# Layer norm: mean and scale on VectorE, gain and offset on GpSimd

## What was changed

For the 30 row blocks of tiles 0 to 6 and the first two of tile 7, VectorE now does (z + negative mean) * scale with two per-row scalars; GpSimd then multiplies by `lng` and adds `lnb`, in place, two full-width passes. The sample rows' block and the last two blocks of tile 7 stay as they were. The store and the reuse of the statistics buffer wait for the last pass on either engine.

```diff
--- before.py
+++ after.py
@@ -477,6 +477,7 @@
     m_xr = [tally("x_in%d" % i, 16) for i in range(5)]
     m_rstd = tally("ln_rstd")
     m_af = tally("ln_affine")
+    m_ab = tally("ln_weights_applied")
     m_y = [tally("y_out%d" % i, 16) for i in range(5)]
 
 
@@ -493,6 +494,10 @@
     def ended(i):
 
         return STEPS[i] if 0 <= i < NST and STEPS[i]["last"] else None
+
+    def on_pool(u):
+
+        return u[2] < 7 or u[2] == 7 and u[3] < 4
 
     def setkey(st):
         return (st["kind"], st["j"], st["r"] if st["kind"] == "d16" else st["T"], st["H"])
@@ -678,7 +683,11 @@
                 for o in range(3):
                     m_rstd.add((u, o))
                 m_af.add((u, 0))
-                m_af.add((u, 1))
+                if on_pool(u):
+                    m_ab.add((u, 0))
+                    m_ab.add((u, 1))
+                else:
+                    m_af.add((u, 1))
         st = ended(i)
         if st:
             k = setkey(st)
@@ -697,6 +706,13 @@
                 m_lr.add((k, 1))
         for w in pieces(i):
             count_piece(w)
+    def wait_out(e, u):
+
+        if on_pool(u):
+            e.wait_ge(m_ab.sem, m_ab.at[(u, 1)])
+        else:
+            e.wait_ge(m_af.sem, m_af.at[(u, 1)])
+
     def rows(u):
 
         return NS if u[2] == 8 else 128
@@ -1258,8 +1274,8 @@
             if not hh:
                 e.wait_ge(m_xr[obuf[o]].sem, m_xr[obuf[o]].at[o])
             hsl = slice(hh * 512, (hh + 1) * 512)
-            if not hh and m_af.at[(o, 0)] > 10:
-                e.wait_ge(m_af.sem, m_af.at[(o, 0)] - 9)
+            if not hh and OUTB.index(o) >= 5:
+                wait_out(e, OUTB[OUTB.index(o) - 5])
             e.scalar_tensor_tensor(out=z[:, hsl], in0=z[:, hsl], scalar=ALPHA, in1=bank[0:rows(u), :], op0=ALU.mult, op1=ALU.add,
                                    accum_out=s[:, hh:hh + 1]).then_inc(m_ed.sem, 1)
             if hh:
@@ -1499,9 +1515,12 @@
                     if u == OUTB[0]:
                         e.wait_ge(m_lnc.sem, 32)
                     e.wait_ge(m_rstd.sem, m_rstd.at[(u, 2)])
-                    e.scalar_tensor_tensor(out=z[:, :], in0=z[:, :], scalar=s[:, 2:3], in1=lng[0:rows(u), :], op0=ALU.add, op1=ALU.mult).then_inc(m_af.sem, 1)
-                    e.wait_ge(m_af.sem, m_af.at[(u, 0)])
-                    e.scalar_tensor_tensor(out=z[:, :], in0=z[:, :], scalar=s[:, 5:6], in1=lnb[0:rows(u), :], op0=ALU.mult, op1=ALU.add).then_inc(m_af.sem, 1)
+                    if on_pool(u):
+                        e.tensor_scalar(out=z[:, :], in0=z[:, :], scalar1=s[:, 2:3], scalar2=s[:, 5:6], op0=ALU.add, op1=ALU.mult).then_inc(m_af.sem, 1)
+                    else:
+                        e.scalar_tensor_tensor(out=z[:, :], in0=z[:, :], scalar=s[:, 2:3], in1=lng[0:rows(u), :], op0=ALU.add, op1=ALU.mult).then_inc(m_af.sem, 1)
+                        e.wait_ge(m_af.sem, m_af.at[(u, 0)])
+                        e.scalar_tensor_tensor(out=z[:, :], in0=z[:, :], scalar=s[:, 5:6], in1=lnb[0:rows(u), :], op0=ALU.mult, op1=ALU.add).then_inc(m_af.sem, 1)
             for w in pieces(i):
                 dve_piece(e, w)
 
@@ -1575,6 +1594,14 @@
             pool_weights(e, i)
             for w in pieces(i):
                 pool_piece(e, w)
+            for u in units(i - 2):
+                if u[0] == "O" and u[3] % 2 and on_pool(u):
+                    z = xr[obuf[u]][0:rows(u)]
+                    e.wait_ge(m_lnc.sem, 32)
+                    e.wait_ge(m_af.sem, m_af.at[(u, 0)])
+                    e.tensor_tensor(out=z[:, :], in0=z[:, :], in1=lng[0:rows(u), :], op=ALU.mult).then_inc(m_ab.sem, 1)
+                    e.wait_ge(m_ab.sem, m_ab.at[(u, 0)])
+                    e.tensor_tensor(out=z[:, :], in0=z[:, :], in1=lnb[0:rows(u), :], op=ALU.add).then_inc(m_ab.sem, 1)
 
 
     def sp_unit(e, u):
@@ -1803,7 +1830,7 @@
                 sp_x(e, OUTB[4])
             for u in units(i - 3):
                 if u[0] == "O" and u[3] % 2:
-                    e.wait_ge(m_af.sem, m_af.at[(u, 1)])
+                    wait_out(e, u)
                     e.dma_start(out=x_rows(o_ys if u[2] == 8 else o_y, u), in_=xr[obuf[u]][0:rows(u), :]).then_inc(m_y[obuf[u]].sem, 16)
                     n = OUTB.index(u)
                     if n >= 1 and n + 4 < len(OUTB):
```

## What the kernel has to compute

```python
def _layer_norm(x, g, b):
    xf = x.astype(jnp.float32)
    mu = xf.mean(-1, keepdims=True)
    var = jnp.square(xf - mu).mean(-1, keepdims=True)
    return ((xf - mu) * lax.rsqrt(var + LN_EPS) * g + b).astype(x.dtype)

def _output(x, oa, ob, ga, gb, w_o, ln_g, ln_b):
    b, s, _ = x.shape                                   # 8, 4096, D_MODEL = 1024
    mix = jnp.concatenate([oa.reshape(b, s, A_W).astype(x.dtype) * jax.nn.silu(ga),
                           ob.reshape(b, s, B_W).astype(x.dtype) * jax.nn.silu(gb)], axis=-1)
    out = jnp.einsum('bse,ed->bsd', mix, w_o)
    return _layer_norm(ALPHA * x + out, ln_g, ln_b)
```

## The kernel as it stood

| | us |
|---|---|
| median of 3 runs (1002.53 to 1005.66) | 1005.21 |
| the profiled execution's own time | 1002.6 |
| span of its slowest core | 1001.1 |
| TensorE busy | 799.4 (80%) |
| VectorE busy | 625.2 (62%) |
| ScalarE busy | 607.5 (61%) |
| GpSimd busy | 50.9 (5%) |

### Its profile

One profiled execution on the slowest core, in us unless ns is written; L12 is line 12 of the kernel. 1 busy time (PEld: TensorE's weight loads), 2 busy tenths in 40 slices (PEclk: granted clock), 3 DMA queues, 4 the chain that ended last, 5 costly groups with the idle time before them and its releaser, 6 DMA issues.

```text
span 1001.1 us, 24992 instructions; the slowest of 8 cores (987.8 to 1001.1 us)
## 1 busy us (share of the span) xinstructions
PE 799.4 (80%) x8694; PEld 474.7 (47%) x8788; DVE 625.2 (62%) x1282; ACT 607.5 (61%) x989; POOL 50.9 (5%) x78
## 2 busy tenths in 40 slices
PE   2779678859779779688788898998999877858764
PEld 1556445635537546456465464454444433424322
DVE  0234245766575766577756466558776777787686
ACT  1446247647557657367676777867675556546652
POOL 1000000101010011010000000000000000000000
PEclk9899789979989979889999999999999999979988
DMA  9977833677783586757374143726352455552443
GB/s 161 188 160 155 166 91 73 97 152 115 166 150 71 126 143 126 185 86 126 93 176 131 41 103 62 231 86 166 125 185 84 136 146 146 156 149 77 141 149 128
DMA packets 139510, 131.25 MB, mean 131 GB/s; under 512 B 63244, under 2 KB 119836, under 8 KB 137468
## 3 DMA queue, kind: packets, MB, share of 16 engines
q1 hardware_dynamic: 108764, 104.78, 36.8%
q0 software_dynamic: 30624, 24.88, 19.2%
HBM read 115.74 MB, written 37.83 MB: 153 GB/s over the span
## 4 chain that ended last, share of the span: by engine, by line
PE 49%; DMA 13%; DVE 12%; issue 12%; ACT 10%; SPq 3%; DVEq 1%; ACTq 0%; POOL 0%; POOLq 0%
PE ps L889 16%; PE ps L901 11%; PE ps L896 8%; PE scores L925 4%; PE ps L959 4%; DMA t_v<-arena 4%; DMA pkva<-arena 3%; PE ps L973 3%; ACT arena L1108 2%; DMA arena<-ca 2%; DMA arena<-wA 2%; DVE arena L1502 2%; DMA t_q<-arena 1%; DVE arena L1415 1%; DVE arena L1456 1%
## 5 line engine op out<-in xcount | busy, mean ns | idle before, releaser
L889 PE MATMUL ps<-xT_sb,arena 128*128 128x512 bf16 x957 | 249.3, 408 | 58.7 <-DMA xT_sb<-xT 21.1
L1108 ACT ACTIVATE arena<-scores 128x1024 bf16<-128x1024 f32 (+1 forms) x236 | 237.6, 1016 | 41.1 <-PE scores L925 40.0
L1415 DVE TENSOR_TENSOR arena<-arena 128x1024 bf16<-128x1024 bf16 (+1 forms) x236 | 159.8, 682 | 83.1 <-ACT arena L1108 81.7
L889 PEld LDWEIGHTS ps<-xT_sb,arena 128*128 128x128 bf16 x1024 | 98.3, 103 | 173.8 <-issue 87.7
L901 PE MATMUL ps<-arena,xT_sb 128*128 128x128 bf16 x2560 | 164.0, 225 | 12.0 <-DMA arena<-wA 3.4
L901 PEld LDWEIGHTS ps<-arena,xT_sb 128*128 128x128 bf16 x2560 | 151.9, 101 | 24.4 <-issue 21.9
L896 PE MATMUL ps<-arena 128*128 128x512 bf16 x485 | 118.2, 392 | 33.6 <-DVE arena L1474 20.2
L925 PE MATMUL scores<-arena 64*128 64x128 bf16 (+1 forms) x1616 | 109.9, 252 | 16.9 <-DMA arena<-arena 9.2
L959 PE MATMUL ps<-arena 128*64 128x128 bf16 (+1 forms) x1616 | 100.2, 241 | 16.7 <-DVE arena L1415 12.3
L1097 ACT COPY arena<-ps 128x512 f32<-128x512 f32 x64 | 37.5, 586 | 124.2 <-PE ps L889 120.2
L973 PE MATMUL ps<-arena 128*64 128x256 bf16 (+2 forms) x904 | 93.8, 284 | 7.4 <-DVE arena L1432 2.8
(11 more groups left out here) (144 smaller groups left out, 821.4 us busy)
## 6 DMA issues: line engine op xcount, KB each, us to landing
arena<-ca SPq DMA_DIRECT2D x48, 256.0 KB, 6.1
arena<-x SPq DMA_DIRECT2D x21, 512.0 KB, 5.3
y<-arena SPq DMA_DIRECT2D x21, 512.0 KB, 3.1
arena<-c_CS SPq DMA_DIRECT2D x16, 512.0 KB, 6.5
xT_sb<-xT POOLq DMA_DIRECT2D x8, 1024.0 KB, 11.4
pkva<-arena SPq DMA_DIRECT2D x32, 256.0 KB, 3.9
arena<-t_v SPq DMA_DIRECT2D x15, 512.0 KB, 5.6
arena<-ca POOLq DMA_DIRECT2D x48, 128.0 KB, 7.1
```

The lines of the kernel that those rows point to most:

```text
L889: mm = e.matmul(bank[:, :], lhsT=w[:, kc, c:c + 128], rhs=rhs, start=(kc == 0), stop=(kc == 7))
L1108: e.activation(out=pT[i % 3][:, :, lo:], in_=scores[i % 2][:, :, lo:], func=AF.Exp, scale=0.125).then_inc(m_ex.sem, 1)
L1415: e.tensor_tensor(out=p, in0=p, in1=m, op=ALU.mult).then_inc(m_mk.sem, 1)
```

## Expected

From about 640 us on TensorE was taken as busy most of the time, waiting mainly for VectorE. Its waits growing 8 to 12 us and the tail 0 to 3 gave 1013 us, range 996 to 1030.

## Measured

The edit cost 1.7% of the run time.

The changed kernel takes 1024.03 us (median of 4 runs, 1019.68 to 1026.04); the kernel before took 1005.43 beside it. The ratio is 1.017, with a 95% interval of 1.0133 to 1.0207: slower by 18.6 us.

A forecast was written before the change was run, and what follows sets the result against it.

The forecast's parts named there:

- the relief: VectorE's layer norm passes: two of 1.28 us become one of 0.81 to 1.28, saving 38 to 53 us over 30 blocks.
- the hold-off: GpSimd's 60 full-width passes each hold VectorE off SBUF by 1.6 us: 96 us, or 43 to 58 net.
- the direction and its mechanism: Slower, chance 0.61: VectorE's two-input masks, mixes and affines mostly can't read SBUF together with GpSimd's passes.
- GpSimd's price: Each added full-width GpSimd pass takes 2.6 us, twice VectorE's; 5.1 us per block against a block every 10 us.
- five row buffers: Layer norm blocks' stores leave some 4 us later, and the row buffers absorb this.
- the sum that turns the hold-off into time: From about 640 us on: TensorE's 47 us of waits grow 8 to 12 us, the tail 0 to 3.
- the tail: Kernel's end, where VectorE finishes with four passes of 1.28 us: crowding adds 0 to 3 us.
- the size of the waits: TensorE's 47 us of waits, mainly for VectorE, grow by about a quarter, 8 to 12 us.
- the worth of VectorE's time: From about 640 us on, VectorE matters by how late its short pieces come, not by its total.
- the case in which VectorE gets its relief and no hold-off: Engines overlap freely: about 12 us off TensorE's waits, 2 off the tail, about 991 us; faster had chance 0.27.
- The rival that fell: Latency theory, from the experiments: stores, SyncE's queue and x loads wait for GpSimd; no chance given.

## Review

### Why the kernel became slower, and where the prediction was right or wrong

**The main cause.** GpSimd and VectorE hold each other off at SBUF. All of it happens in the second part of the kernel, from VectorE's first full-width layer norm pass at about 670 us on, where VectorE also multiplies exp by the mask, gates the attention output (the mix) and adds the residual. A GpSimd pass over 128x1024 f32 with both inputs in SBUF takes 2.34 us, and a VectorE instruction with two SBUF inputs that comes in that time stands still until it is over: a mix of 0.68 us that started at 837.22 us, 0.37 us into a GpSimd pass, ended at 840.05, 0.55 us after that pass. VectorE's new pass, with one SBUF input, is held too: 0.81 us in the median, 2.90 at the longest, and about 18 of the 70 us of hold-off are its own (means of 1463 ns over 19 and 1351 over 11, against 806 without GpSimd's passes). With the GpSimd passes left out, and with them the gain and the offset, the kernel took 982.9 us, 2.4% under the kernel before. With the same relief, and GpSimd reading as much as in the change but with a result that nobody used or waited for, it took 1027.0 us; the change itself took 1024.0. The kernel before took 1007.5 beside the first two and 1005.4 beside the change. So the relief was worth 24 us and the hold-off cost 44. The Trainium skill, SBUF — State Buffer, section Who interferes with whom, states such a lock, held for a whole instruction, between a GpSimd instruction that reads SBUF and a VectorE one with two SBUF inputs. The runs agree: the mix went from 684 to 1363 ns, the residual add with one input in PSUM stayed at 684, and with GpSimd only writing, in memsets of 0.55 us, mask and mix kept their 0.68 us.

**Right: the direction and its mechanism.** The prediction said slower, since masks, mixes and affines (the layer norm passes with gain and offset) have two SBUF inputs and could not run beside GpSimd's reads. The masks went from 685 to 1044 ns and the mixes from 684 to 1363. That its own new pass would be held as well it did not see.

**Right: the relief.** The one pass with two per-row scalars was put between 0.81 and 1.28 us; it takes 0.81 when it isn't held. With the GpSimd passes left out VectorE was relieved of 51 us in the second part, near the top of the 38 to 53 predicted. The Trainium skill, VectorE: DVE Perf Modes, section Mode 2×_2P, says that a one-source fp32 instruction between SBUF and SBUF takes both ports and yields two results a cycle; 0.81 us against 1.28 agrees in kind.

**Right: GpSimd's price.** Assumed were 2.6 us a pass, twice VectorE's; measured were 2.34 unheld and 2.4 to 2.6 on average. The Trainium skill, GPSIMD Engine Reference, section 3.1, has 4497 ns for an addition of 2048 fp32 elements; half of that, an estimate of 2.25 us, is close. Also right: five row buffers take up the later stores. With the stores freed of GpSimd, which read as before, the stretch from VectorE's first full-width pass to the start of the last block's was 337.3 us long on core 3, against 337.6 with the change as it was.

**Too large: the hold-off.** Predicted were 1.6 us for each of 60 passes, 96 us. In that stretch VectorE was busy 260.9 us after, against 190.7 with GpSimd's passes left out: 70 us, 1.2 us a pass. Net of the relief, VectorE got 19 us more and not 43 to 58.

**Wrong: what that costs.** The step that failed is the sum that turns the hold-off into time. It had two terms, that TensorE's waits "would grow by about a quarter, 8 to 12 us", and 0 to 3 us more in the tail, and from that 1013 us; that TensorE's own work could take longer was put at nothing. The loss was 18.6 us, over twice the 8 forecast. On core 3, from the first full-width pass to the end, 325.5 us became 345.5. Of these 20.0 us, 9.3 are idle time of TensorE until its last product (49.8 to 59.1); 3.6 are a longer tail after that product (12.6 to 16.3, rounded), where a VectorE pass of 1.28 us took 3.36 beside GpSimd; and 7.1 us are TensorE's own work, the same 1938 products in 270.2 us and not 263.1. This last term is the one that the sum lacked.

It comes for the most part from the clock. A product of 128x512 takes 379 ns in the median while the granted clock is at the higher level (2.4 GHz) and 631 at the lower (1.2), and up to TensorE's last product the clock was granted at 0.91 and not 0.94, so at the lower level for 0.18 and not 0.12 of the time ((1 - 0.91)/0.5 and (1 - 0.94)/0.5). TensorE was busy at the lower level for 44.5 us and not 29.0; of the 15.5 us more, four tenths ((631 - 379)/631) are 6.2 us, an estimate of what the clock took of the 7.1. The falls go with TensorE's waits. With the change the clock of core 3 fell 11 times in this stretch, each time during or just after an idle time of TensorE, of 1.6 to 7.7 us; in the kernel before it fell 7 times, 5 of them so (3.0 to 6.9 us). It is the same from kernel to kernel: on core 3 the idle time until the last product was 34 us with the GpSimd passes left out, 50 before, 59 with the change and 99 where GpSimd's reads were added to the unchanged kernel, the granted clock 0.95, 0.94, 0.91 and 0.87, and the 1938 products took 257.9, 263.1, 270.2 and 282.1 us. The order isn't strict: with the passes left out, core 4 took 263.1 us for them at 36 us of idle time. That the waits bring the clock down is read from this order in time; no run changed the clock by itself.

**Right by luck: the size of the waits.** The 9.3 us fell within the 8 to 12 because two misses cancelled. VectorE's time was to grow by 43 to 58 us and grew by 19, and each of these microseconds cost TensorE over twice what was forecast: 9.3 us for 19, where the prediction had 8 to 12 for 43 to 58. Besides, the forecast time was taken at the low end of its own terms, 8 to 15 us.

**Wrong behind it: the worth of VectorE's time.** The prediction said that VectorE matters by how late its short pieces come and not by its total, and gave some 12 us of TensorE's waits and 2 in the tail for the case in which VectorE gets its relief and no hold-off: 991 us. With the GpSimd passes left out it was 982.9. On core 3 TensorE's idle time fell by 15.5 us and the tail by 2.5, not far from these two, and TensorE's own work by 5.2, for which again there was no term. A relief of 51 us was worth 23 in the stretch on core 3; 70 us of hold-off cost 41 (39 averaged over the 8 cores); and GpSimd's reads added to the unchanged kernel, 86 us of hold-off, cost 72 (ratio 1.0719). That the price rises as VectorE fills is argued from these three, not tested: in the last it was busy 327 of 394 us. The time expected for that kernel, 1035 us, missed in the same way, by pricing VectorE's time too low.

**The rival that fell.** That stores and x loads wait for GpSimd, and SyncE's single queue with them, was the other reading of the trace. Taking that wait away, with GpSimd reading as much, left the kernel at 1.0204 of the time before (1.0137 to 1.0272), and adding GpSimd's reads without any wait cost 7.2%.

### What to carry to other kernels

Before elementwise work is moved from VectorE to GpSimd, list what VectorE will run at the same time. Here each instruction with two SBUF inputs, and the fast one-input pass of 0.81 us, stood still for up to a whole GpSimd pass, so the question was not whether GpSimd had time but whether VectorE had slack. A pass with two inputs of 128x1024 cost GpSimd 2.34 us; two of them saved VectorE 1.75 us per block and took back 2.3 (70 us over 30 blocks). A hold-off appears as busy time of a group that was not touched, with an unchanged median and a long maximum, and in the chain inside the "issue" time, so compare the untouched groups first. And where TensorE will wait more or less, put a term for its own work into the sum: here it was 7.1 us of 20.0.

### What the runs showed of the hardware that was not expected

- VectorE's hold-offs are not found among the waits: 70 us of them were in the trace as busy time. The mix's median stayed at 684 ns while its longest was 2837.
- GpSimd is held in turn: with GpSimd's reads added to the unchanged kernel its first pass of a block averaged 3.35 us, its second 2.65.
- A one-input pass of VectorE is not safe from it in every case: the pass of 0.81 us took up to 2.90 beside GpSimd's reads, while a TENSOR_REDUCE of 128x512, which also has one SBUF input, took 0.69 us each of the 8 times that it began inside a GpSimd pass on core 3.
- Memsets of GpSimd, 131 us of them, left the two-input groups of VectorE at 684 and 686 ns, and the kernel at 988.0 us, near the 982.9 without any.
- TensorE's granted clock in the second part went from 0.94 to 0.87 when GpSimd's reads were added to the unchanged kernel, and the same 1938 products took 19 us longer (263.1 to 282.1). So a delay on VectorE was paid in TensorE's waits and, as far as the clock follows from these, a second time in its work.
